# Order of the first loads, halves of the first weight tile, and fewer warming products in a hybrid decoder layer

**Trace summary.** One profiled execution on the slowest core, in us unless ns is written; L12 is line 12 of the kernel. 1 busy time (PEld: TensorE's weight loads), 2 busy tenths in 40 slices (PEclk: granted clock), 3 DMA queues, 4 the chain that ended last, 5 costly groups with the idle time before them and its releaser, 6 DMA issues.

```text
span 831.3 us, 11149 instructions
## 1 busy us (share of the span) xinstructions
PE 821.0 (99%) x3833; PEld 682.0 (82%) x3833; DVE 579.2 (70%) x672; ACT 450.6 (54%) x456; POOL 73.3 (9%) x73
## 2 busy tenths in 40 slices
PE   9999999999999999999999999999999999999995
PEld 8888888888888888888888888888888888888873
DVE  5877434434557885432455588898899899899978
ACT  4655424433466663333233333578887887878640
POOL 1000000100000000000000000622211111100121
PEclk9999999999999999999999999999999999999999
DMA  6333324553233323234432926699999999999582
GB/s 209 93 109 90 101 84 148 200 177 101 76 101 101 101 88 114 85 94 139 151 90 77 352 102 253 203 320 418 388 393 397 395 394 390 400 377 384 227 317 106
DMA packets 112338, 173.45 MB, mean 209 GB/s; under 512 B 7402, under 2 KB 90003, under 8 KB 100534
## 3 DMA queue, kind: packets, MB, share of 16 engines
q1 hardware_dynamic: 106486, 159.80, 54.7%
q0 software_dynamic: 5824, 13.30, 4.4%
HBM read 163.49 MB, written 16.30 MB: 216 GB/s over the span
## 4 chain that ended last, share of the span: by engine, by line
PE 97%; DVE 2%; ACT 0%; issue 0%; DVEq 0%; POOL 0%; POOLq 0%
PE psA L689 8%; PE psA L691 8%; PE psA L690 8%; PE psA L876 7%; PE psA L878 7%; PE psA L877 7%; PE psB L691 6%; PE psB L690 6%; PE psB L689 6%; PE psB L903 3%; PE psB L902 3%; PE psB L901 3%; PE psD L691 2%; PE psC L691 2%; PE psD L690 2%; PE psC L689 2%
## 5 line engine op out<-in xcount | busy, mean ns | idle before, releaser
L1588 DVE TENSOR_TENSOR elo<-est,ehi 128x2048 fp32r<-128x2048 f32 x94 | 211.1, 2287 | 26.0 <-ACT ehi L1206 25.8
L1206 ACT ACTIVATE ehi<-est 128x2048 fp32r<-128x2048 f32 x94 | 177.6, 1917 | 41.5 <-DMA est<-in_w_exp_down_dram 24.9
L1378 DVE TENSOR_TENSOR wlo<-wst,whi 128x1024 fp32r<-128x1024 f32 (+1 forms) x76 | 95.0, 1251 | 86.5 <-ACT whi L1037 85.3
L1037 ACT ACTIVATE whi<-wst 128x1024 fp32r<-128x1024 f32 (+1 forms) x76 | 81.9, 1078 | 77.2 <-PE psB L691 30.7
L876 PE MATMUL psA<-ehi,xe_hi 128*128 128x512 f32 x256 | 101.4, 396 | 0.0
L878 PE MATMUL psA<-ehi,xe_lo 128*128 128x512 f32 x256 | 100.0, 390 | 0.0
L877 PE MATMUL psA<-elo,xe_hi 128*128 128x512 f32 x256 | 99.7, 390 | 0.0
L689 PE MATMUL psB<-xT_hi,whi 128*128 128x512 f32 x208 | 81.1, 390 | 0.0
L691 PE MATMUL psB<-xT_hi,wlo 128*128 128x512 f32 x208 | 81.0, 389 | 0.0
L690 PE MATMUL psB<-xT_lo,whi 128*128 128x512 f32 x208 | 81.0, 389 | 0.0
L878 PEld LDWEIGHTS psA<-ehi,xe_lo 128*128 128x128 f32 x256 | 48.1, 188 | 10.2
(11 more groups left out here) (371 smaller groups left out, 1536.3 us busy)
## 6 DMA issues: line engine op xcount, KB each, us to landing
est<-in_w_exp_gate_dram SPq DMA_DIRECT2D x32, 1024.0 KB, 12.3
est<-in_w_exp_up_dram SPq DMA_DIRECT2D x32, 1024.0 KB, 11.4
est<-in_w_exp_down_dram SPq DMA_DIRECT2D x32, 1024.0 KB, 12.5
wst<-in_w_in_dram SPq DMA_DIRECT2D x60, 512.0 KB, 3.9
wst<-in_w_branch_r_dram SPq DMA_DIRECT2D x8, 640.0 KB, 4.3
ys<-zero POOLq DMA_DIRECT2D x8, 512.0 KB, 2.9
wst<-in_w_branch_a_dram SPq DMA_DIRECT2D x8, 512.0 KB, 3.6
o_st<-in_w_out_dram SPq DMA_DIRECT2D x8, 512.0 KB, 4.4
```

Source lines behind the costliest of these rows:

```text
L1037: A(whi[p][:, 0:K, :], wst[p][:, 0:K, :], ACT.Copy).then_inc(w_hi, 1)
L1206: A(ehi[s][:], est[s][:], ACT.Copy).then_inc(gu_hi if s < 4 else d_hi, 1)
L1378: V.tensor_tensor(wlo[p][:, 0:K, :], wst[p][:, 0:K, :], whi[p][:, 0:K, :], ALU.subtract).then_inc(w_lo, 1)
L1588: V.tensor_tensor(elo[s][:], est[s][:], ehi[s][:], ALU.subtract).then_inc(gu_lo if s < 4 else d_lo, 1)
```

**Old kernel.**

| what | value |
| --- | --- |
| device time, median of 3 (lowest to highest) | 833.96 us (833.56 to 834.3) |
| span of the profiled execution | 831.3 us |
| own device time of the profiled execution | not recorded apart from the three above |
| TensorE busy | 821.0 us, 99% |
| VectorE, ScalarE busy | 579.2 us (70%), 450.6 us (54%) |
| granted clock, each stretch of the first 100 us | 1.00 |
| DMA at 2 to 4, 4 to 6, 6 to 8, 8 to 10, 10 to 12 us | 311, 322, 349, 378, 207 GB/s |
| transposes of x's tiles 0, 1, 2, 3 begin | 4.51, 5.91, 10.61, 12.43 us |
| first half of the first product begins | 11.61 us |
| second half of it begins | 15.84 us |

**Task.**

```python
z = x @ w_in[l]
h_a, b_a, c_a, x_r, y_r, g_a, g_r = jnp.split(z, SPLITS, axis=-1)
...
xc = causal_dwconv(x_r, conv_r_w[l]) + conv_r_b[l]
r_gate = jax.nn.sigmoid(block_diag(xc, w_rg_a[l], b_rg_a[l]))
i_gate = jax.nn.sigmoid(block_diag(xc, w_rg_x[l], b_rg_x[l]))
log_a = -RG_C * r_gate.astype(jnp.float32) * jax.nn.softplus(-rg_lambda[l].astype(jnp.float32))
```

**Change tried.** The first weight tile is loaded in two halves of 256 KB, and each half is rounded apart. The sync engine waits for x's tile 0 before it issues the load of tile 2, and for tile 1 before it issues that of tile 3; the loads behind them follow later by as much. There are 7 and 2 warming products behind the transposes of x's tiles 1 and 2, where there were 17 and none (19 with the 2 after tile 0, now 11 with them; 7 more stand ahead of tile 0 in both). All four transposes of x are ahead of the first half of the product. The transpose of the rows moves from between the two halves of the first product to behind the second, and on VectorE `lo(1, 1)` moves from behind `chan` to ahead of it.

```diff
+            sp.dma_start(wst[0][:, 0:KD // 2, :], part(win_v, COL_XR, 0)[:, 0:KD // 2, :]).then_inc(first_landed, 16)
+            sp.dma_start(wst[0][:, KD // 2:KD, :], part(win_v, COL_XR, 0)[:, KD // 2:KD, :]).then_inc(w_landed[0], 16)
+            sp.wait_ge(x_landed[0], 16)
             load_x(2)
+            sp.wait_ge(x_landed[1], 16)
             load_x(3)
...
             x_back(1)
-            early_warm(17)
+            early_warm(7)
             x_back(2)
+            early_warm(2)
+            x_back(3)
+            pe.wait_ge(first_lo, 1)
+            pe.wait_ge(xt_lo, 2)
+            first_half(range(KD // 2))
             pe.wait_ge(w_lo, 1)
-            pe.wait_ge(xt_lo, 2)
-            first_half(range(2))
-            x_back(3)
-            first_half(range(2, KD))
-            pe.wait_ge(rows_landed, 16 * 8)
-            pe.transpose(psB[0][:, 0:NROW], rows[0:NROW, :], ident[0:NROW, 0:NROW]).then_inc(chan_t, 1)
+            first_half(range(KD // 2, KD))
...
             product(psA[0][:, SH:S], (whi[0], wlo[0]), [buf[:, :, SH:S] for buf in (xT_hi, xT_lo)], KD
                     ).then_inc(tile_done, 1)
+            pe.wait_ge(rows_landed, 16 * 8)
+            pe.transpose(psB[0][:, 0:NROW], rows[0:NROW, :], ident[0:NROW, 0:NROW]).then_inc(chan_t, 1)
             xr(1, 1, first=True)
...
                 if t == 1:
-                    hi((0, 0), 0, first=True)
+                    act.wait_ge(first_landed, 16)
+                    A(whi[0][:, 0:KD // 2, :], wst[0][:, 0:KD // 2, :], ACT.Copy).then_inc(first_hi, 1)
+                    act.wait_ge(w_landed[0], 16)
+                    A(whi[0][:, KD // 2:KD, :], wst[0][:, KD // 2:KD, :], ACT.Copy).then_inc(w_hi, 1)
...
                 if t == 1:
-                    lo(0, 0)
+                    dve.wait_ge(first_hi, 1)
+                    V.tensor_tensor(wlo[0][:, 0:KD // 2, :], wst[0][:, 0:KD // 2, :], whi[0][:, 0:KD // 2, :],
+                                    ALU.subtract).then_inc(first_lo, 1)
+                    dve.wait_ge(w_hi, 1)
+                    V.tensor_tensor(wlo[0][:, KD // 2:KD, :], wst[0][:, KD // 2:KD, :], whi[0][:, KD // 2:KD, :],
+                                    ALU.subtract).then_inc(w_lo, 1)
+            lo(1, 1)
             dve.wait_ge(chan_t, 1)
             V.tensor_copy(chan[:, 0:NROW], psB[0][:, 0:NROW]).then_inc(chan_ready, 1)
-            lo(1, 1)
```

More of the change, by code:

```diff
@@ L243, in trunk_moe @@
         w_landed = [sem(f"w_landed{p}") for p in range(3)]
+        first_landed = sem("first_landed")
+        first_hi = sem("first_hi")
+        first_lo = sem("first_lo")
         w_hi = sem("w_hi")
@@ L414, in _ @@
             load_x(1)
-            load(0, 0, part(win_v, COL_XR, 0))
+            sp.dma_start(wst[0][:, 0:KD // 2, :], part(win_v, COL_XR, 0)[:, 0:KD // 2, :]).then_inc(first_landed, 16)
+            sp.dma_start(wst[0][:, KD // 2:KD, :], part(win_v, COL_XR, 0)[:, KD // 2:KD, :]).then_inc(w_landed[0], 16)
+            sp.wait_ge(x_landed[0], 16)
             load_x(2)
+            sp.wait_ge(x_landed[1], 16)
             load_x(3)
```

**Estimate beforehand.** The prediction took TensorE to bound the kernel: 1.9 us gained early are lost in a wait of some 2.5 us, with 0.5 on top, so 833.96 + 0.5 and some allowance for late loads gave 834.7 us, range 833.2 to 836.4.

**After the run.** The edit hardly moved the run time (+0.31%).

| what | before | changed |
| --- | --- | --- |
| device time, median (lowest to highest) of 7 | 833.56 us (833.09 to 834.3) | 835.95 us (835.2 to 837.59) |
| ratio to before, 95% interval | | 1.0031 (1.0021 to 1.0041) |
| span of the profiled execution | 831.3 us | 835.1 us |
| its own device time | not recorded apart | 836.78 us |
| TensorE busy | 821.0 us | 820.5 us |

The change makes the kernel 2.4 us slower by the medians. The profiled execution is one of the slower of the seven, so its spans overstate the loss. TensorE's busy time is nearly the same, but it doesn't say where the loss is: time at half clock counts as busy too.

What follows compares the result with a forecast made beforehand.

Steps and rivals of the forecast that it cites:

- the gain would be lost in that wait: TensorE before the first gate product: 1.9 us gained earlier, lost in a wait of some 2.5 us, 0.5 us on top.
- VectorE's chain from `chan` to the end of `xc_lo`: VectorE: a solid chain of 8.3 us, less 0.25 us for lo(1, 1) taken out; xc_lo ends at about 24.95 us.
- the prediction's strongest rival: VectorE: all 1.1 us of lo(1, 1) saved, transposes sooner; gate product at about 23.5, kernel 833.0 us; no separate chance given.
- when `chan` starts: VectorE's copy to chan, behind the whole first product: starts at about 16.9 us instead of 15.77.
- the four transposes of x would end at about 10.8 us: TensorE's start: ten warming products go and two come, 1.8 us less; transposes end at about 10.8 us.
- the clock's fall: TensorE's clock, granted in full so far, falling in the new idle time: a way further down, no size given.
- the held back loads: Rival in the follow-up, not the prediction: held back loads are the main cause; without holding, 834 us or under; no chance given.
- allowance: Whole kernel: some allowance for late loads on top of 833.96 + 0.5, giving 834.7 us; a late load adds a few tenths.

**Why the prediction was right in its mechanism and short in its size.**

**The main cause.** The transpose of the channel rows was moved behind the whole first product. The copy to `chan` starts only then, and VectorE needs 8.1 us from it to the end of `xc_lo`, the rest of the convolution's result, for which TensorE's first gate product waits. TensorE, which never idled there before, stands 2.8 us. With this move alone undone (and with it `lo(1, 1)`, the rest of the next weight tile, put back behind `chan`) the kernel took 832.53 us where before took 833.92, ratio 0.9986; with these two moves alone put into the kernel before it took 837.33, ratio 1.0040. The changed kernel is at 1.0031.

**Right: the gain would be lost in that wait.** The prediction had VectorE's chain from `chan` to the end of `xc_lo` as 8.3 us less 0.25 for `lo(1, 1)` taken out; it measured 8.14 in both traces of the changed kernel, where it was 8.34. Taking out 1.1 us of work gained only 0.2, because VectorE then waited 0.83 us for ScalarE's rounding of the gate weights, which stands behind small operations on `chan`. So the prediction's strongest rival, that all of the 1.1 us would be saved, did not come.

**Too small: when `chan` starts.** The forecast was 16.9 us; it was 18.36 in one trace of the changed kernel and 18.24 in the other. The step that failed is that the four transposes of x would end at about 10.8 us. It added up TensorE's work, ten warming products of 0.23 us less and two more, and took x's last loads to be there. They were not. In the second trace, whose first transposes ran as fast as in the first trace of before, tile 2 made TensorE wait 0.31 us and tile 3 0.88, and the first product started at 12.10 us: without these 1.19 us it would have been 10.9, about as forecast. The product itself took 5.87 us, against 5.8 forecast. So the second product started at 17.97, 0.85 us sooner than the 18.82 of before, not 1.9, and the gate product at 26.48, where before has 24.29 in one trace and 24.70 in another: about 2 us later, not 0.5. That is most of the 2.4 us.

**Left out of the sum: the clock behind the wait.** The prediction named the clock's fall only as a risk. In the first trace of the changed kernel TensorE did nothing from 23.78 to 26.60 us, the granted clock fell to 0.50, and the way from the first gate product to that of the next tile took 8.50 us where before took 6.83: 1.7 us more. In its second trace the same program stood as long, kept the clock at 1.00 and took 6.90. Of 14 executions of the changed kernel eight took 835.18 to 835.95 us and six 836.78 to 838.17, and the six have the lower mean granted clock, 0.993 or 0.994 against 0.996 or more. So my estimate for the mean is 6/14 of the 1.9 us between the two groups' medians, 0.8 us; only one execution of each group was traced. With twelve products of ones in the wait the traced execution kept the clock and took 6.96, and the ratio was 1.0020 (1.0011 to 1.0029) against 1.0031 and 1.0034; but these intervals overlap, and the median, 835.96 us, was no lower, so that run doesn't settle the price. It does fit the groups: the lower group's median lies about 1.9 us over the kernel before, and the filled wait 2.0 over its own, both the price of the late start alone. The Trainium skill, "TensorE: Matmul & The Clock Gate", Part 1, says that the default state is throttled and activity releases the throttle, and that the count of slow matmuls at a start differs from run to run. The durations in the traces agree: the 8 transposes that start at 4.5 us took from 1.12 to 1.80 us in one and the same program. The granted clock reads 1.00 there and doesn't show it.

**Rival that fell: the held back loads.** With x's tiles 2 and 3 loaded at once, all else as changed, the wait ahead of the gate product was 2.79 us and the ratio 1.0035 (1.0021 to 1.0049). The gate product came 0.4 us sooner than in the changed kernel's second trace, so holding the loads back has a part in the late start, too small to be seen in these times.

The time, 835.95 us, lies in the range of 833.2 to 836.4, near its top. But "within 0.2%" had 0.74 of the chance, and the ratio is 1.0031 with an interval wholly above 1.002; "slower by over 0.2%" had 0.20. The forecast was 0.7 us over the kernel before and the measured median is 2.4 us over it. The sum lacked 1.4 us of `chan`'s start, against which it had 0.2 us of allowance, and it had nothing for the clock.

**What to carry to other kernels.**

Before moving a small instruction behind a large one on the bound engine, count the chain that hangs on it through the other engines: here a single transpose of 0.27 us fed 8 us of VectorE's work, and its place was worth 2.8 us of waiting. Work taken out of such a chain gains only as far as no other wait takes its place, and a load whose issue waits for another needs its landing counted too. Put a wait of TensorE into the sum with the chance of a fallen clock behind it, and look at the single executions and not only at their median: here the median of the changed kernel lies in the group with the higher clock.

**What the runs showed of the hardware that was not expected.**

The same 2.8 us of standing still was followed by half clock in one execution of a program and by full clock in another. With the late transpose alone on the kernel before the clock fell only at about 28.4 us, more than a microsecond after the work had begun again at 26.96.

The clock can also fall with TensorE never idle, and cost almost nothing. In the first trace of the kernel before it fell to 0.50 at about 506.4 us and stayed there for some 3 us. TensorE was busy all the time before; from 498.4 us on, products 16 columns wide (128x16) and transposes took more than half of it. In the six traces without a fall there TensorE waits about 1.5 us for VectorE between 500 and 520 us; in this one, and in the one with the loads not held back, where the clock read 0.83 between 510 and 520 us, it doesn't. The lost time took the place of that wait, and the stretch to the end was no longer than in the others.

At the start of each kernel seven warming products took 3.36 us, 0.48 each, twice the 0.23 of later ones, while the granted clock read 1.00. There the durations show what the reading doesn't. (A product of ones shows as two records; a transpose as one, unlike what stands ahead of the prediction.) The end of that slow stretch differs from one execution to another: in two traces of the kernel before x's first transposes took 1.12 and 1.80 us, those of tile 1 began 0.7 us apart and the first gate product 0.4 us apart. So a single trace doesn't resolve a difference of that size.
